# Second block: the two key heads of 64 features in one tile of the projection

### Which function is being tuned?

```python
h = _rmsnorm(x, norm_g[l])
proj = h @ w_in[l]
(qa, kca, vca, ksa, vsa, kwa, vwa, za, ga, qb, kb, vb, zb) = jnp.split(proj, offsets, axis=-1)
...
qb = _rope(_heads(qb, N_HEADS_B, HEAD_DIM_B)).reshape(B, S, N_KV_B, GROUP_B, HEAD_DIM_B)   # 16 heads of 64
o_b = _banded_attention(qb, _rope(_heads(kb, N_KV_B, HEAD_DIM_B)), _heads(vb, N_KV_B, HEAD_DIM_B),
                        WIN_B, sink=sinks[l].reshape(N_KV_B, GROUP_B))                      # 2 key heads
y_b = o_b.reshape(B, S, WIDTH_B) * jax.nn.silu(zb)
x = x + jnp.concatenate([y_a, y_b], axis=-1) @ w_out[l]
```

### Which lines change?

The projection of attention B's keys takes one unit in place of two: its tile holds key head 0 in rows 0 to 63 and key head 1 in rows 64 to 127. It is rotated by itself behind the unit 1, one tile wide. Behind unit 2 TensorE multiplies the rotated tile with the constant `swap64`, which exchanges the halves of the rows (and changes the sign of one) into PSUM; ScalarE copies rows 0 to 63 with a scale of -1 to `proj2[:, KB + 1]` and rows 64 to 127 to `kb_second[:, 0]`. The rest of the work of unit j moves to unit j-1 on each engine (the diff is cut there). GpSimd copies rows 64 to 127 of the rotated tile to `kb_second[:, 1]`, clears them there, and clears rows 64 to 127 of `KB + 1`. `B_STEP` waits for the two copies and for one more clearing. The tile `KB + 1` still exists in `proj2`, and no unit is evicted into it.

```diff
--- before.py
+++ after.py
@@ -60,7 +60,7 @@
 
 UNIT_TILES = ([SLAB] * (2 * N_IN) + [8] * 6 + [4] * 8 + [SLAB] * 32
               + ([KT] * (2 * FF_GROUP) + [FF_GROUP] * KT) * FF_FULL + [KT] * (2 * FF_LAST) + [FF_LAST] * KT
-              + [KT] * 56 + [SLAB] * 32)
+              + [KT] * 55 + [SLAB] * 32)
 U_IN = 0
 U_IN_B = U_IN + N_IN
 U_UQ = U_IN_B + N_IN
@@ -70,8 +70,8 @@
 U_FF = U_O_B + KT
 U_FFL = U_FF + FF_FULL * FF_UNITS
 U_IN2 = U_FFL + 2 * FF_LAST + KT
-N_IN2 = 48
-CMP_AFTER = 32
+N_IN2 = 47
+CMP_AFTER = 31
 
 
 def second_sequence():
@@ -241,9 +241,9 @@
 KN, VM = 0, 8
 
 KCA, KSA, KWA, QA, KB, QB, VCA, VSA, VWA, VB, GA, ZA, ZB = 0, 2, 4, 6, 14, 16, 24, 26, 28, 30, 31, 32, 40
-IN2_TILES = [KB, KB + 1, *range(QB, QB + 8), VB, *range(ZB, ZB + 8), KCA, KCA + 1, VCA, VCA + 1, KSA, KSA + 1,
+IN2_TILES = [KB, *range(QB, QB + 8), VB, *range(ZB, ZB + 8), KCA, KCA + 1, VCA, VCA + 1, KSA, KSA + 1,
              KWA, KWA + 1, VSA, VSA + 1, VWA, VWA + 1, *range(QA, QA + 8), GA, *range(ZA, ZA + 8)]
-B_STEP, A_STEP = 14, 45
+B_STEP, A_STEP = 13, 44
 
 
 class Count:
@@ -325,7 +325,7 @@
             g_hi = once.enter_context(nc.sbuf_tensor("g_hi", [P, FF_GROUP, S], F32R))
             g_lo = once.enter_context(nc.sbuf_tensor("g_lo", [P, FF_GROUP, S], F32R))
             conv = once.enter_context(nc.sbuf_tensor("conv", [P, 4, S], F32))
-        proj2 = sb("proj2", [P, N_IN2, S])
+        proj2 = sb("proj2", [P, N_IN2 + 1, S])
         dk_second = sb("dk_second", [P, HEADS, S])
         kr_second = sb("kr_second", [P, S])
         gated = sb("gated", [P, 2, S])
@@ -383,6 +383,7 @@
         y_zero = sem("y_zero")
         gates_ready = sem("gates_ready")
         pad_zero, pad_moved, pad_ready = sem("pad_zero"), sem("pad_moved"), sem("pad_ready")
+        swap_ready, swap_copied = sem("swap_ready"), sem("swap_copied")
         cmp_rows_copied, cmp_rows_T = sem("cmp_rows_copied"), sem("cmp_rows_T")
         cmp_x, cmp_x_hi, cmp_x_lo, cmp_hidden, cmp_kv, cmp_kv_copied = (
             sem("cmp_x"), sem("cmp_x_hi"), sem("cmp_x_lo"), sem("cmp_hidden"), sem("cmp_kv"),
@@ -1040,64 +1041,70 @@
                     pe.wait_ge(tok_copied, 15)
                 if CMP_AFTER <= j < CMP_AFTER + 8:
                     compress(j - CMP_AFTER)
-                if j == 2:
+                if j == 1:
                     pe.wait_ge(unit_evac, before)
-                    rotate(3, 5, proj2, KB, "swap32", 2)
-                elif j in (4, 6, 8, 10):
+                    rotate(3, 5, proj2, KB, "swap32", 1)
+                elif j == 2:
+                    pe.wait_ge(roped, 4)
+                    nc.tensor.matmul(ps[:, OUT, 0:S], con("swap64"), proj2[:, KB, :], start=True, stop=True
+                                     ).then_inc(swap_ready, 1)
+                elif j in (3, 5, 7, 9):
                     pe.wait_ge(unit_evac, before)
-                    rotate(2 + j // 2, 5, proj2, QB + j - 4, "swap32", 2, 2 + j // 2)
-                elif j == 11:
+                    at = 4 + (j - 3) // 2
+                    rotate(at, 5, proj2, QB + j - 3, "swap32", 2, at)
+                elif j == 10:
                     pe.wait_ge(unit_evac, before)
                     pe.wait_ge(rot_used, 8)
                     to_tokens(12, proj2, [VB], 1)
...
-                if j == 14:
+                if j == 13:
                     pe.wait_ge(roped, 8)
                     pe.wait_ge(tok_copied, 13)
-                    pe.wait_ge(pad_ready, HEADS + 2)
+                    pe.wait_ge(swap_copied, 2)
+                    pe.wait_ge(pad_ready, HEADS + 3)
...
@@ -1464,41 +1471,48 @@
                 if CMP_AFTER <= j < CMP_AFTER + 8:
                     for part in range(2):
                         ahead(U2["cmp", j - CMP_AFTER], part)
-                if j in (14, 18):
-                    silu_z(j // 18, ZB + j - 14, u)
-                elif j in (43, 47):
-                    silu_z(2 + j // 47, ZA + j - 43, u)
-                if j == 11:
+                if j in (13, 17):
+                    silu_z(j // 17, ZB + j - 13, u)
+                elif j in (42, 46):
+                    silu_z(2 + j // 46, ZA + j - 42, u)
+                if j == 3:
+
+                    act.wait_ge(swap_ready, 1)
+                    nc.scalar.activation(proj2[0:64, KB + 1, :], ps[0:64, OUT, 0:S], ACT.Copy, scale=-1.0
+                                         ).then_inc(swap_copied, 1)
+                    nc.scalar.activation(kb_second[64:128, 0, :], ps[64:128, OUT, 0:S], ACT.Copy
+                                         ).then_inc(swap_copied, 1)
+                elif j == 10:
                     copy_tokens(12, proj2, [VB], 1)
...
@@ -2021,8 +2035,8 @@
                 if a < len(some):
                     maxima(some[a])
 
-            def rope2(at, bank, tile, d):
-                rope(at, bank, rope_part.rearrange("p a b -> p (a b)"), proj2, tile, 2, con(f"cos{d}"), con(f"sin{d}"))
+            def rope2(at, bank, tile, d, n=2):
+                rope(at, bank, rope_part.rearrange("p a b -> p (a b)"), proj2, tile, n, con(f"cos{d}"), con(f"sin{d}"))
 
             for j in range(N_IN2):
                 u = U2["in", j]
@@ -2035,30 +2049,30 @@
                 if CMP_AFTER <= j < CMP_AFTER + 8:
                     for part in range(2):
                         ahead(U2["cmp", j - CMP_AFTER], part)
-                if j == 2:
-                    rope2(3, 5, KB, 64)
-                elif j in (4, 6, 8, 10):
-                    rope2(2 + j // 2, 5, QB + j - 4, 64)
...
+                if j == 1:
+                    rope2(3, 5, KB, 64, 1)
+                elif j in (3, 5, 7, 9):
+                    rope2(4 + (j - 3) // 2, 5, QB + j - 3, 64)
...
@@ -2135,8 +2149,9 @@
             pool.wait_ge(x_ready, XN["y1"] + KT)
             nc.gpsimd.memset(y[:, :, :], 0.0).then_inc(y_zero, 1)
 
-            pool.wait_ge(roped, 4)
-            second_half(HEADS + 1, proj2[64:128, KB:KB + 2, :], kb_second[64:128, :, :])
+            pool.wait_ge(swap_ready, 1)
+            second_half(HEADS + 1, proj2[64:128, KB, :], kb_second[64:128, 1, :])
+            nc.gpsimd.memset(proj2[64:128, KB + 1, :], 0.0).then_inc(pad_ready, 1)
 
 
 
@@ -2188,7 +2203,7 @@
         i["w_in_2"][0][:, o[n]:o[n + 1]] for n in range(13))
     pad = np.zeros((D, P - 24), np.float32)
     second = _tiles(np.concatenate(
-        [kca, ksa, kwa, qa, kb[:, :64], kb[:, :64], kb[:, 64:], kb[:, 64:], qb, vca, vsa, vwa, vb, ga, pad,
+        [kca, ksa, kwa, qa, kb, kb, qb, vca, vsa, vwa, vb, ga, pad,
          za, zb], axis=1))
     second = second[IN2_TILES]
     second[-1] = np.roll(second[-1], HEADS, axis=1)
```

More of the change, by code:

```diff
@@ L1052, in _ @@
                     to_tokens(12, proj2, [VB], 1)
-                elif j == 21:
+                elif j == 20:
                     pe.wait_ge(unit_evac, before)
@@ L1056, in _ @@
                     rotate(8, 5, proj2, KCA, "swap64", 2)
-                elif j == 25:
+                elif j == 24:
                     pe.wait_ge(unit_evac, before)
                     rotate(9, 5, proj2, KSA, "swap64", 2, 9)
-                elif j == 27:
+                elif j == 26:
                     pe.wait_ge(unit_evac, before)
                     rotate(10, 5, proj2, KWA, "swap64", 2, 10)
-                elif j == 29:
+                elif j == 28:
                     pe.wait_ge(unit_evac, before)
@@ L1066, in _ @@
                     to_tokens(13, proj2, [VSA])
-                elif j == 31:
+                elif j == 30:
                     pe.wait_ge(unit_evac, before)
@@ L1070, in _ @@
                     to_tokens(14, proj2, [VWA])
-                elif j in (34, 36, 38, 40):
+                elif j in (33, 35, 37, 39):
                     pe.wait_ge(unit_evac, before)
-                    at = 11 + (j - 34) // 2
-                    rotate(at, SCORE + (at - 11) % 2, proj2, QA + j - 34, "swap64", 2, at - 1)
-                elif j == 41:
+                    at = 11 + (j - 33) // 2
+                    rotate(at, SCORE + (at - 11) % 2, proj2, QA + j - 33, "swap64", 2, at - 1)
+                elif j == 40:
                     pe.wait_ge(unit_evac, before)
@@ L1085, in _ @@
                     pe.wait_ge(tok_copied, 16)
-                if j == 37:
+                if j == 36:
                     compress_rows(0)
+                elif j == 40:
+                    compress_rows(1)
                 elif j == 41:
-                    compress_rows(1)
+                    compress_kv()
                 elif j == 42:
-                    compress_kv()
-                elif j == 43:
                     compress_scores()
@@ L1097, in _ @@
                     step(a_maps, j - A_STEP)
-                if j in (45, 46):
-                    compress_turn(j - 45)
-                    if j == 46:
+                if j in (44, 45):
+                    compress_turn(j - 44)
+                    if j == 45:
                         pe.wait_ge(cmp_T_copied, 2)
@@ L1466, in _ @@
```

(57 more changed lines are left out.)

### What does the profiler show before the change?

One profiled execution on the slowest core, in us unless ns is written; L12 is line 12 of the kernel. 1 busy time (PEld: TensorE's weight loads), 2 busy tenths in 40 slices (PEclk: granted clock), 3 DMA queues, 4 the chain that ended last, 5 costly groups with the idle time before them and its releaser, 6 DMA issues.

```text
span 1829.0 us, 34113 instructions
## 1 busy us (share of the span) xinstructions
PE 1761.7 (96%) x14240; PEld 1718.0 (94%) x14240; DVE 1249.9 (68%) x1782; ACT 904.5 (49%) x1493; POOL 101.0 (6%) x61
## 2 busy tenths in 40 slices
PE   4999999999999999999999999999999999999997
PEld 4999999999989999999999999999899999998897
DVE  7896899697687667667667656656655565654653
ACT  8454545454455445445445445435544544555553
POOL 0002331123200000000000000000000000000000
PEclk9999999899999999999999999999999999999999
DMA  9798778588727667656656655545154434653331
GB/s 377 294 409 312 267 267 291 186 285 293 268 100 245 209 201 229 215 194 231 212 197 229 219 183 180 185 168 173 58 187 166 143 128 143 233 194 106 107 118 47
DMA packets 103256, 377.17 MB, mean 206 GB/s; under 512 B 11584, under 2 KB 11968, under 8 KB 102976
## 3 DMA queue, kind: packets, MB, share of 16 engines
q1 hardware_dynamic: 103104, 374.99, 58.9%
HBM read 372.85 MB, written 2.10 MB: 205 GB/s over the span
## 4 chain that ended last, share of the span: by engine, by line
PE 86%; DVE 8%; ACT 3%; issue 3%; DVEq 0%; DMA 0%; SPq 0%; ACTq 0%
PE ps L585 25%; PE ps L587 24%; PE ps L586 24%; DVE ada_acc L1542 3%; PE ps L705 2%; PE ps L640 2%; ACT masks L1235 1%; PE ps L739 1%; PE ps L618 1%; DVE w_lo L1527 1%; PE ps L724 1%; DVE probs L1670 1%; PE ps L747 1%; PE ps L689 1%; PE ps L626 1%
## 5 line engine op out<-in xcount | busy, mean ns | idle before, releaser
L585 PE MATMUL ps<-h_hi,w_hi 128*128 128x256 f32 x3264 | 945.2, 290 | 10.6 <-DVE h_lo L1606 5.2
L586 PE MATMUL ps<-h_lo,w_hi 128*128 128x256 f32 x3264 | 927.8, 284 | 0.0
L587 PE MATMUL ps<-h_hi,w_lo 128*128 128x256 f32 x3264 | 927.7, 284 | 0.0
L1527 DVE TENSOR_TENSOR w_lo<-raw,w_hi 128x1024 fp32r<-128x1024 f32 x481 | 587.8, 1224 | 308.4 <-ACT w_hi L1122 305.3
L1122 ACT ACTIVATE w_hi<-raw 128x1024 fp32r<-128x1024 f32 x512 | 539.9, 1056 | 422.2 <-PE ps L587 400.1
L585 PEld LDWEIGHTS ps<-h_hi,w_hi 128*128 128x128 f32 x3264 | 630.8, 193 | 17.1 <-issue 13.7
L586 PEld LDWEIGHTS ps<-h_lo,w_hi 128*128 128x128 f32 x3264 | 631.2, 193 | 0.9
L587 PEld LDWEIGHTS ps<-h_hi,w_lo 128*128 128x128 f32 x3264 | 630.4, 193 | 0.0
L1542 DVE SCALAR_TENSOR_TENSOR ada_acc<-raw,c_act,ada_acc 128x1024 f32<-128x1024 f32 x180 | 246.2, 1382 | 4.2 <-DMA raw<-in_ada 1.0
L585 PE MATMUL ps<-g_hi,w_hi 128*128 128x256 f32 x704 | 200.8, 285 | 0.6 <-DVE conv L1902 0.6
L587 PE MATMUL ps<-g_hi,w_lo 128*128 128x256 f32 x704 | 199.2, 283 | 0.0
(11 more groups left out here) (222 smaller groups left out, 1361.8 us busy)
## 6 DMA issues: line engine op xcount, KB each, us to landing
raw<-in_weights SPq DMA_DIRECT2D x512, 512.0 KB, 3.9
raw<-in_ada SPq DMA_DIRECT2D x192, 512.0 KB, 4.9
x<-in_x SPq DMA_DIRECT2D x1, 2048.0 KB, 13.5
out_y<-x SPq DMA_DIRECT2D x3, 512.0 KB, 2.9
consts<-in_consts SPq DMA_DIRECT2D x1, 798.0 KB, 8.4
out_y<-x SPq DMA_DIRECT2D x2, 256.0 KB, 3.1
params<-in_params SPq DMA_DIRECT2D x1, 504.0 KB, 7.0
probs<-in_pos_q SPq DMA_DIRECT2D x1, 128.0 KB, 2.1
```

Of the source, the lines that this page charges most:

```text
L585: nc.tensor.matmul(out, wh, hi[:, k, :], start=start, stop=False)
L586: nc.tensor.matmul(out, wh, lo[:, k, :], start=False, stop=False)
L587: last = nc.tensor.matmul(out, wl, hi[:, k, :], start=False, stop=stop)
L1527: V.tensor_tensor(w_lo[:, h % W_SLOTS, :], raw[:, raw_slot("w", h), :], w_hi[:, h % W_SLOTS, :].bitcast(F32), ALU.subtract).then_inc(lo_dv ...
```

### What were the times without the change?

| | before |
|---|---|
| median of 3 runs | 1828.13 us (1826.05 to 1828.79) |
| profiled execution | 1830.76 us |
| span of its profile | 1829.0 us |
| TensorE busy | 1761.7 us, 96% |
| VectorE, ScalarE, GpSimd busy | 1249.9, 904.5, 101.0 us |
| mean granted TensorE clock | 0.989 |
| read from HBM | 372.85 MB |

### What happened to the run time?

About level: a run takes 0.34% less time than it did.

| | before | after |
|---|---|---|
| median | 1827.04 us (8 runs, 1825.41 to 1828.79) | 1822.03 us (8 runs, 1820.51 to 1823.60) |
| ratio | | 0.9966 (95% interval 0.9957 to 0.9975) |
| profiled execution, its span | 1830.76, 1829.0 us | 1822.42, 1820.6 us |
| TensorE busy | 1761.7 us | 1753.4 us |
| read from HBM | 372.85 MB | 371.80 MB |

The medians are 5.0 us apart, the ratio means 6.2 us (4.6 to 7.9).

The account below looks back on a forecast made before the run. The prediction took TensorE to set the pace, so that the time is its number of products. Its terms, -5.8 + 0.1 + 0.3 + 0.1 = -5.3 us, took 1828.1 to 1822.8 us, range 1819.5 to 1826.3.

Parts of the forecast that it names:

- TensorE sets the pace, and the unit is worth its products: In the 20 us from 1360 TensorE is busy throughout; removing one unit of 48 products was to save 5.8 us.
- The rotation of two tiles against two single products: Behind the pair of units, 0.7 us against two products of about 0.35 each: even, perhaps 0.1 us for one more switch.
- The rotation directly behind the pair: Directly behind the pair of units, TensorE was to wait about 0.3 us for the eviction that the rotation needs.
- The product that swaps the key's halves: One unit later it needs the rotated key, for which VectorE has some 5.8 us; 0.1 us was added.
- Sum -5.3 us: Over the changed stage: -5.8 + 0.1 + 0.3 + 0.1 = -5.3 us, taking 1828.1 to 1822.8 us.
- the three small terms: Added around the rotation and swap: 0.1 us for a switch, 0.3 for the eviction, 0.1 for the rotated key.
- TensorE's waits: In the rest of the stage, moved up by one unit with distances unchanged, waits of 2.9 and 1.2 us stay.
- The stretch at a granted clock of 0.53 from 1644: Later in the stage, the stretch from 1644 us at granted clock 0.53 was to stay after the change.
- The strongest way to the other side: Behind the pair, two lowered-clock stretches (3.8 us) and a 3 us swap hold give 1829.6 us; slower had chance 0.03.

### Why was the prediction right, and where it missed?

The change makes this kernel faster by 5.0 us in the medians, 1827.04 to 1822.03 (ratio 0.9966, 0.9957 to 0.9975), where 1822.8 was predicted. **The main cause is the 48 products of one projection unit that TensorE no longer does**, at 0.12 us each. With 48 products of the same shape put back into the changed kernel, and no weights loaded or split for them, the ratio to the kernel before was 1.0001 (0.9989 to 1.0012), and the profile shows 5.75 us for them. With 46 products taken out of one unit in the middle of the kernel before, its weights still loaded and split, the evictions behind it came 5.5 us earlier, and the time fell by 3.8 us (2.2 to 5.7).

Step by step:

- *TensorE sets the pace, and the unit is worth its products, 5.8 us.* Right. The profile has 5.76 us for a unit, and with 48 products put back all 5.75 us came back.
- *The rotation of two tiles against two single products is even, plus 0.1 for a switch.* Right in sum. The products themselves are 0.1 us cheaper (0.34 + 0.25 = 0.59 in place of 0.67), but the first product of a unit behind such a switch takes 0.3 us in place of 0.12, and there is one switch more: 0.96 us after against 0.86 before.
- *The rotation directly behind the pair waits 0.3 us for the eviction.* The wait is there, 0.28 us over the pace of 0.12, but the term is too large. It left out that the unit behind the pair started slowly before the change too and lost 0.19 us there, so the net cost was 0.1.
- *The product that swaps the key's halves waits 0.1 us for the rotated key.* No wait: VectorE ended the key 0.7 us before TensorE asked for it.
- *Sum -5.3 us.* In the profiles the stage gained 5.57 us (evictions 5.36 us earlier, after a start 0.21 us later); the three small terms summed to 0.2 us (0.1 + 0.1 + 0) and not 0.5. Whole times, with their interval of 4.6 to 7.9 us, cannot tell 5.3 from 5.57, so that the medians come so near to the sum is partly luck.
- *TensorE's waits of 2.9 us for the low part of attention B's output and of 1.2 us for the turned probabilities stay.* Right, they are there to the tenth.
- *The stretch at a granted clock of 0.53 from 1644 stays.* **Wrong.** In the profile after, that stretch is at 1.00, and the same work takes 9.33 us in place of 12.37. That is why the two profiled spans differ by 8.4 us, more than the medians with their 5.0. The work is that of 32 narrow products of attention A's compressed scores, 15 columns each, and the unit around them. Five profiles have it. With two units of keys, as before the change, it took 12.37 us, 10.80 (one other unit emptied of its products behind the pair) and 9.33 (one emptied in the middle); with one unit of keys 9.33 and 9.32 (48 products put back). So the fall comes and goes without the change. Whether it is as frequent after the change as before is not shown, with 2 of 3 profiles against 0 of 2. The interval of 4.6 to 7.9 us for the gain holds the 5.57 of the stage and not the 8.4 of the two profiles; its mean of 6.2 leaves room for a part of the 3.0. The cause of the fall stays open. Widened from 15 to 128 columns at nearly the same duration, the stretch was at full clock in both kernels tried (9.33 us twice), too few to tell. Done three times over, in one execution, TensorE was at 0.50 for 17 us, 11 of them in the narrow products, while it was busy throughout.
- *The strongest way to the other side: the new wait brings stretches of lowered clock, and VectorE, with splits queued ahead, holds the swap product for 3 us.* Neither came here; with 0.3 us of wait the clock stayed at full, and VectorE was done in time. It wasn't far-fetched: where one unit directly behind the pair lost its products, TensorE waited 2.0 us for a weight split and then ran at 0.50, and of 5.5 us only 1.7 were left at the next eviction.

The last point bears on dropping a unit whole. Taking out 46 products without their splits, directly behind the pair, measured 0.9991 (0.9981 to 1.0001): there VectorE waited 1.24 us for a high part, which ScalarE could make only behind the eviction of the pair, and TensorE then waited for VectorE. The change takes out products and splits together, and a whole unit of products still stands behind the pair. In its profile VectorE waited the same 1.24 us for a high part, TensorE never for a low part, and from 1332.18 to 1333.38 VectorE did the rotary steps, about where it did one more split before. That dropping the splits too was needed for this is argued; no run keeps them and drops a unit of the pair.

The Trainium skill, "TensorE: Matmul & The Clock Gate", "What's actually happening", names two levels, 1.2 GHz as the throttled default and 2.4 GHz released by activity, and says that the same kernel starts with different numbers of slow products from run to run. The rows agree on the two levels: product starts of 0.21 us against 0.12, and a granted clock of 0.50 or 1.00 for whole stretches. They differ from run to run too, here in the middle of the kernel and not at its start, with 12.37 or 9.33 us for the same work. As for the release by activity, with 96 narrow products TensorE was granted 0.50 while it was busy throughout, and there the measurement decides. The same page, "Wait — 56ns, not 53.3ns?", gives start-to-start as columns over 2.4 GHz plus 2.5 ns. Estimated by it a unit of 48 products of 256 columns would be 5.2 us; the profile measures 5.76, and the measurement decides.

### What carries over to other kernels?

In a stage where TensorE is busy to the last microsecond, count products: a weight tile that holds the same features twice costs a whole unit, and a permutation product of 0.25 us, with copies on an engine that has room, replaces it here. Count the first product behind each switch too: it took 0.3 us in place of 0.12. Look at what runs just ahead before taking products away: where the weight splits ran only just ahead, 2.0 us came back as a wait of TensorE and, of the rest, some 1.8 as lowered clock (5.5 less 1.7 less 2.0, an estimate). And compare two profiles stretch by stretch, from the same event to the same event, with the granted clock beside it, before the difference of their spans is believed.

### What did the runs show of the hardware?

- A busy TensorE can be granted half clock: with 96 products of 15 columns in a row (1634.11 to about 1650 us) it was at 0.50 from about 1639 to 1656 us with no idle time in any stretch, and back at 1.00 after 6 us of products of 256 columns. This is one execution.
- Products of 128 columns were hardly slower than those of 15: 3.74 us against 3.64 for 32 instructions at full clock.
- Identical work ahead of the change ended at different times: the first eviction of the second block started between 1324.77 and 1327.73 us in the eight profiles, a spread of 3.0 us, more than half of what the change is worth. They form two groups by the granted clock in the first block: the four that started at 1327.19 us or later had 0.79 from 344 to 352 us, the four at 1325.65 or earlier had 1.00 there. Both groups hold kernels with and without the change.
